# Weighted sum of the values: all 128 queries stationary in one load instead of two column tiles of 64

## The chip, the core and the metric

The kernel runs on one core of a Trainium2 chip. Its time is the device time in microseconds (us) of one execution; before the change the median of three runs is 3215.59 us (3212.34 to 3218.21). The engines are TensorE (PE; its loads of the stationary operand are listed apart as PEld), VectorE (DVE), ScalarE (ACT), GpSimd (POOL) and SyncE (SP), which issues the weight transfers.

## What is computed

Two transformer blocks in a row, all in float32, on 512 tokens of width 1024 (the second block also has 256 context tokens). The first block has two layers, and each has three kinds of causal attention: diff (4 heads, two softmax maps mixed into one, values 128 wide), dsa (4 heads, a top-k choice of keys, values 64 wide) and fox (4 heads with forget gates, values 64 wide). The second block has two layers with 16 heads of 64: a window attention in the first (128 tokens to each side, and the context; the context attends to itself), a global one in the second, each followed by a mixture of 32 experts. The step that the change touches is the last of each attention, cut here to one kind:

```python
p_lat, p_ctx = _joint_softmax(s_lat, s_ctx, sink)
return (jnp.einsum('bhgqk,bkhd->bqhgd', p_lat.astype(v.dtype), vb)
        + jnp.einsum('bhgqk,bkhd->bqhgd', p_ctx.astype(vc.dtype), vc))
```

## The kernel before

Queries are taken in tiles of 128 (P). One unit is one query tile with one head (window, global, diff), or with two heads or maps (fox, dsa, ctx). `make_plan` writes the order of all steps out by hand, and every engine walks the same list. In `attend`, a unit passes through five steps, spread over four turns of the loop, so that on TensorE one turn is: the scores of unit i (L945), the transposes of the probabilities of unit i-2 (L958), and the weigh of unit i-3 (L968). ScalarE does the exponentials and copies the transposed blocks from the bank TR to PT; VectorE does the maxima and, for diff, mixes the two maps. Into the turns of the first block, twelve steps "ada" (L983) a layer are slipped, matmuls with 2 stationary columns.

The weigh sums over keys, in blocks of 128 keys: `weighed` gives for each output its first column in the bank, its width and the list of value blocks. The width is 65 (64 values and a column for the sum of the probabilities), or 128 for diff. A unit has as many blocks as its key range: window 4 or 5 (two context blocks and 2 or 3 local ones), ctx 4, global 6, diff t+1 and fox and dsa 2(t+1) for query tile t = 0 to 3. The stationary operand is the transposed probabilities, PT, 128 keys by 128 queries, and the values V move through. The matmul is written as two column tiles: the loop at L967 takes 64 queries at a time (HALF_ROWS), each with its own load and its own matmul, to partitions 0 to 63 and 64 to 127 of the same bank. The weigh waits for the copies of its last transposes (tr_free) and raises pj_full or part_done with its last matmul.

The scores of most units have 64 stationary rows, in two halves of the array (form 64*128), those of fox have 128; the transposes are 128*128.

Of the kernel before, what the change touches and what calls it, by code (L numbers as in the profile page):

```python
# [16 lines left out]
P = 128  # L17
# [26 lines left out]
HALF_ROWS = P // 2  # L44
# [489 lines left out]
def build(nc, ins, out, until=99, debug=None):  # L534
# [5 lines left out]
    with ctx:  # L540
        def sb(name, words, dt=F32):
            return ctx.enter_context(nc.sbuf_tensor(name, [P, words], dt))[:, :]
# [14 lines left out]
        PT = sb("PT", 2 * 1024)  # L557
# [78 lines left out]
        RT, o = {}, 0  # L636
# [115 lines left out]
        def weighed(u):  # L752

            if u.kind == "diff":
                return [(0, P, [V1d[:, b, u.h * P:(u.h + 1) * P] for b in range(u.keys)])]
            if u.kind == "fox":
                return [(65 * m, 65, [V1f[:, b, u.h + m, :] for b in range(u.keys)]) for m in range(2)]
            if u.kind == "dsa":
                return [(65 * m, 65, [V1s[:, b, :] for b in range(u.keys)]) for m in range(2)]
            g = u.h // 4  # L760
            if u.kind == "ctx":
                return [(65 * (2 * m + u.slot), 65, [V2[:, XT_TILES + b, g + m, :] for b in range(2)]) for m in range(2)]
            return [(65 * u.slot, 65, [V2[:, b, g, :] for b in [XT_TILES, XT_TILES + 1] + u.lat])]
# [97 lines left out]
        def _(pe):  # L861
            mm, turn = nc.tensor.matmul, nc.tensor.transpose

            def pj_slot(use):
                if use >= 2:
                    pe.wait_ge(pj_free, use - 1)
                return PJ[:, use % 2, :]

            def tr_slot(use):
                if use >= 2:  # L870
                    pe.wait_ge(tr_free, use - 1)
                return TR[:, use % 2, :]
# [20 lines left out]
            for s in steps:  # L893
# [3 lines left out]
                elif s.kind == "project":  # L897
# [3 lines left out]
                    n = sum(c[1] for c in s.w.cols)  # L901
                    bank = pj_slot(s.pj)
                    w = unit_tile(s.w)
                    for c in range(DC):
                        m = mm(bank[:, 0:n], XT1[:, c, s.t * P:(s.t + 1) * P], w[:, c, 0:n], start=c == 0,  # L905
                               stop=c == DC - 1)
                    m.then_inc(pj_full, 1)
                elif s.kind == "stage_turn":
                    pe.wait_ge(stg_ready, s.stg + 1)
                    bank = tr_slot(s.tr[0])  # L910
                    base = (s.stg % 2) * 640
                    for k in range(s.count):
                        m = turn(bank[0:s.rows, k * P:(k + 1) * P], STG[:, base + k * s.rows:base + (k + 1) * s.rows],  # L913
                                 identF)
                    m.then_inc(tr_full, 1)
                elif s.kind == "forget":

                    pe.wait_ge(logf_ready, s.l + 1)
                    bank = pj_slot(s.pj)
                    for t in range(XT_TILES):  # L920
                        for j in range(t + 1):
                            m = mm(bank[:, 4 * t:4 * t + 4], triF if j == t else onesF, FT[3][:, 4 * j:4 * j + 4],
                                   start=j == 0, stop=j == t)
# [10 lines left out]
                elif s.kind == "scores":  # L934
# [8 lines left out]
                    for k, (col, n, lhsT, rhs) in enumerate(ps):  # L943
                        bank = col // 512
                        m = mm(SC[:, u.sc % 2, col:col + n], lhsT, rhs, start=all(p[0] // 512 != bank for p in ps[:k]),  # L945
                               stop=all(p[0] // 512 != bank for p in ps[k + 1:]), skip_group_check=True)
                    m.then_inc(sc_full, 1)
                elif s.kind == "turn":
# [6 lines left out]
                    for k, use in enumerate(u.tr):  # L955
                        bank = tr_slot(use)
                        for b, src in enumerate(blocks[4 * k:4 * k + 4]):
                            m = turn(bank[:, b * P:(b + 1) * P], src, identF)  # L958
                        m.then_inc(tr_full, 1)
                elif s.kind == "weigh":  # L960
                    u = s.u
                    pe.wait_ge(tr_free, u.tr[-1] + 1)
                    bank = pj_slot(u.pj) if u.slot == 0 else PJ[:, u.pj % 2, :]
                    o = (u.index % 2) * 1024
                    for col, n, vs in weighed(u):
                        for b, v in enumerate(vs):
                            for r in range(0, P, HALF_ROWS):  # L967
                                m = mm(bank[r:r + HALF_ROWS, col:col + n], PT[:, o + r:o + r + HALF_ROWS], v, start=b == 0,  # L968
                                       stop=b == len(vs) - 1)
                            o += P  # L970
                    if u.full:
                        m.then_inc(pj_full, 1)
# [2 lines left out]
                elif s.kind == "ada":  # L975
                    w_ready(pe, s.w)
                    pe.wait_ge(c_silu, 1)
                    bank = pj_slot(s.pj)
                    w = unit_tile(s.w)

                    for c in range(DC):
                        for g in range(4):
                            m = mm(bank[32 * g:32 * g + 2, 0:P], SCT[:, 2 * c:2 * c + 2], w[:, c, g * P:(g + 1) * P],  # L983
                                   start=c == 0, stop=c == DC - 1)
# [20 lines left out]
                elif s.kind == "qk_turn":  # L1005
                    q = s.s
                    pe.wait_ge(stg_ready, q.stg[-1] + 1)
                    for k, use in enumerate(s.tr):
                        bank = tr_slot(use)
# [6 lines left out]
                        for b in range(4):  # L1016
                            m = turn(bank[:, b * P:(b + 1) * P], STG[:, base + b * step:base + b * step + P], identF)
# [4 lines left out]
                elif s.kind == "route":  # L1022
                    pe.wait_ge(router_loaded, 16 * 4 * (s.l + 1))
                    pe.wait_ge(tr_free, s.tr_before)
                    bank = pj_slot(s.pj[0])
                    for t in range(s.tiles):
# [3 lines left out]
                        for c in range(DC):  # L1030
                            for r in range(0, P, HALF_ROWS):
                                m = mm(dst[r:r + HALF_ROWS], XT2[:, c, t * P + r:t * P + r + HALF_ROWS],
                                       RWT[:, c * ROUTER:(c + 1) * ROUTER], start=False, stop=c == DC - 1)
                    m.then_inc(pj_full, 1)

                    bank = pj_slot(s.pj[1])
# [5 lines left out]
                    for j in range(s.tiles):  # L1042
                        m = mm(bank[:, s.tiles * EXPERTS:(s.tiles + 1) * EXPERTS], onesB,
                               MASKB[:, j * EXPERTS:(j + 1) * EXPERTS], start=j == 0, stop=j == s.tiles - 1)
                    m.then_inc(pj_full, 1)
                    bank = pj_slot(s.pj[2])
# [3 lines left out]
                elif s.kind == "moe":  # L1050
                    T0, S0, J0 = s.tr[0], s.sc[0], s.pj[0]
                    m = units[s.base:s.base + 3 * EXPERTS]
# [87 lines left out]
                    o = over[s.l]  # L1140
# [4 lines left out]
                    with pe.Fori(0, MAX_OVER) as j:  # L1145
                        with pe.If(j < count):
# [8 lines left out]
                            for k in range(2):  # L1155
                                w = slot_tile(3 + k).rearrange("p (c n) -> p c n", c=DC)
                                for c in range(DC):
                                    x = mm(SC[:, 0, k * 512:(k + 1) * 512], XETO[:, c, :], w[:, c, :], start=c == 0,
                                           stop=c == DC - 1)
# [7 lines left out]
                            for h in range(2):  # L1167
                                for c in range(4):
                                    x = mm(PJ[:, h, :], HTDO[:, c, :], w[:, c, h * 512:(h + 1) * 512], start=c == 0,
                                           stop=c == 3)  # L1170
# [1017 lines left out]
```

## Time and profile before

| what | before |
|---|---|
| median of 3 runs | 3215.59 us |
| the profiled execution | 3218.1 us |
| its span, first to last instruction | 3216.2 us |
| mean granted TensorE clock | 0.931 |
| TensorE matmul busy | 2803.1 us, 27097 instructions |
| weight load busy | 1651.6 us, 27101 instructions |
| VectorE, ScalarE, GpSimd busy | 1150.4, 700.0, 347.9 us |
| L968 matmul | 3904 instructions, 169.4 us busy |
| L968 load | 3904 instructions, 137.1 us busy |

A busy time is the union of the instructions' durations. Matmuls are pipelined, and several may be under way at once, so the distance from one start to a later start says more than the busy time or the mean duration. A form such as "128*64 128x65 f32" reads: 128 rows by 64 columns of the array held by the stationary operand, 128 partitions by 65 moving columns, float32. The granted clock is the share of 2.4 GHz that the chip gave TensorE: 1.00 or 0.50.

### The profile page before, as it was taken

Reading aid. Unit: us, or ns where it says so; the run is one execution under the profiler, and the core shown is the slowest. Engines: PE = TensorE matmul, PEld = TensorE weight load, DVE = VectorE, ACT = ScalarE, POOL = GpSimd, SP = SyncE. Lnnn points to the kernel's source line nnn. Section 1 sums busy time; section 2 is a strip of 40 time slices with the busy share of each in tenths; the row PEclk is TensorE's granted clock in tenths of the full one; section 3 lists DMA queues with packets and bytes.
Section 4 is the critical chain, followed back from the end, with each engine's and each line's share of the span. In section 5 each row is a group of like instructions: output and inputs, shape, how many; then the busy total and the mean of one; then the engine's idle time right before and its main releaser. Section 6 shows DMA issues by size and latency. Waiting matters only on the chain.

```text
span 3216.2 us, 65150 instructions
## 1 busy us (share of the span) xinstructions
PE 2803.1 (87%) x27097; PEld 1651.6 (51%) x27101; DVE 1150.4 (36%) x2598; ACT 700.0 (22%) x1458; POOL 347.9 (11%) x617
## 2 busy tenths in 40 slices
PE   7999989998967999957999999449999499999991
PEld 4444645444634466535666666224565366666660
DVE  2572743654633245331212121256333312121213
ACT  1102511103511067311111111111564111111110
POOL 2000510002410000011010101120000101010101
PEclk9999999999988999978999999769999699999995
DMA  6113741124732000156999999541000589999983
GB/s 235 68 53 131 238 116 68 59 73 158 238 130 92 27 28 2 53 203 243 399 392 397 392 395 394 207 149 53 1 2 26 211 342 397 394 395 394 395 332 127
DMA packets 157979, 643.97 MB, mean 200 GB/s; under 512 B 20437, under 2 KB 25104, under 8 KB 141440
## 3 DMA queue, kind: packets, MB, share of 16 engines
q1 hardware_dynamic: 114624, 517.59, 42.1%
q0 software_dynamic: 43200, 124.24, 11.3%
q8 instruction: 106, 1.74, 0.2%
q14 instruction: 49, 0.40, 0.0%
HBM read 589.73 MB, written 52.03 MB: 200 GB/s over the span
## 4 chain that ended last, share of the span: by engine, by line
PE 47%; DVE 4%; DMA 2%; issue 2%; ACT 2%; POOL 1%; POOLq 0%; ACTq 0%; DVEq 0%
PE SC L1080 14%; PE SC L1086 7%; PE PJ L1109 7%; PE PJ L885 6%; PE PJ L1117 4%; PE SC L945 2%; PE PJ L968 2%; PE TR L958 2%; PE TR L1066 1%; ACT PT L137 1%; DVE PR L137 1%; PE TR L1096 1%; DVE TMP L137 1%; DMA PR<-y_rows,SMI 1%; DVE G L137 1%
## 5 line engine op out<-in xcount | busy, mean ns | idle before, releaser
L885 PE MATMUL PJ<-WR,XT 128*128 128x512 f32 x1088 | 485.1, 603 | 12.4 <-issue 10.8
L905 PE MATMUL PJ<-WR,XT 128*128 128x512 f32 (+2 forms) x1152 | 478.0, 572 | 1.5 <-ACT XT L137 0.8
L137 ACT ACTIVATE PT<-TR 128x512 f32<-128x512 f32 (+3 forms) x384 | 177.9, 494 | 1131.9 <-PE TR L1096 956.3
L905 PEld LDWEIGHTS PJ<-WR,XT 128*128 128x128 f32 x1152 | 217.3, 192 | 242.5 <-issue 217.6
L885 PEld LDWEIGHTS PJ<-WR,XT 128*128 128x128 f32 x1088 | 207.6, 194 | 259.2 <-issue 259.2
L137 DVE TENSOR_TENSOR PR<-G 128x384 f32<-128x384 f32 x64 | 35.7, 558 | 796.6 <-ACT G L137 796.6
L137 DVE COPY XT<-PJ 32x256 f32<-32x256 f32 (+1 forms) x384 | 195.9, 510 | 144.4 <-PE PJ L1109 114.4
L1080 PE MATMUL SC<-WR,XT 128*64 128x256 f32 x2112 | 243.7, 384 | 0.0
L137 DVE TENSOR_REDUCE SM<-SC 128x1 f32<-128x768 f32 (+6 forms) x208 | 173.7, 835 | 181.1 <-PE SC L945 174.2
L1080 PE MATMUL SC<-QK,XT 128*64 128x256 f32 x1984 | 226.2, 381 | 0.0
L880 PE MATMUL TR<-KF,G 128*128 128x128 f32 x320 | 60.2, 348 | 161.2 <-DVE G L137 155.2
L945 PE MATMUL SC<-QK 64*128 64x512 f32 (+7 forms) x512 | 188.5, 531 | 10.1 <-ACT PR L137 10.1
L1080 PEld LDWEIGHTS SC<-WR,XT 128*64 128x64 f32 x2112 | 150.0, 138 | 86.4 <-issue 15.5
L137 ACT ACTIVATE PR<-SC,SM 128x256 f32<-128x256 f32 (+5 forms) x288 | 182.0, 650 | 33.6 <-DVE SM L137 24.7
L1080 PEld LDWEIGHTS SC<-QK,XT 128*64 128x64 f32 x1984 | 139.8, 137 | 79.6 <-issue 12.3
L968 PE MATMUL PJ<-V,PT 128*64 128x65 f32 (+1 forms) x3904 | 169.4, 233 | 0.7 <-DVE XS L137 0.6
L958 PE MATMUL TR<-KF,PR 128*128 128x128 f32 x976 | 149.8, 283 | 8.8 <-DVE PR L137 8.4
L968 PEld LDWEIGHTS PJ<-V,PT 128*64 128x64 f32 x3904 | 137.1, 138 | 35.9 <-issue 34.3
L137 ACT ACTIVATE XT<-TR 128x384 f32<-128x384 f32 (+1 forms) x228 | 118.1, 534 | 136.3 <-PE TR L1066 92.3
L137 ACT ACTIVATE QK<-TR 128x512 f32<-128x512 f32 (+4 forms) x100 | 54.5, 561 | 417.3 <-PE TR L913 296.2
L2129 POOL DMA_DIRECT2D y_rows<-XT x64 | 35.0, 547 | 999.1 <-DVE XT L137 982.9
L958 PEld LDWEIGHTS TR<-KF,PR 128*128 128x128 f32 x976 | 106.3, 143 | 66.4 <-ACT PR L137 42.8
(188 smaller groups left out, 3047.0 us busy)
## 6 DMA issues: line engine op xcount, KB each, us to landing
WR<-in_w_gate_dram SPq DMA_DIRECT2D x34, 2048.0 KB, 8.5
QK<-in_w_down_dram SPq DMA_DIRECT2D x34, 2048.0 KB, 14.1
WR<-in_w_up_dram SPq DMA_DIRECT2D x32, 2048.0 KB, 8.4
QK<-in_w_up_dram SPq DMA_DIRECT2D x32, 2048.0 KB
QK<-in_w_gate_dram SPq DMA_DIRECT2D x30, 2048.0 KB, 8.4
WR<-in_w_down_dram SPq DMA_DIRECT2D x30, 2048.0 KB, 14.3
WR<-in_w_ada_dram SPq DMA_DIRECT2D x24, 2048.0 KB, 8.0
WR<-in_w_in_dram SPq DMA_DIRECT2D x14, 2048.0 KB, 8.0
```

The lines of the kernel that those rows point to most:

```text
L137: return lambda *a, **k: Signal(make(*a, **k), self)
L880: m = turn(bank[:, k * P:(k + 1) * P], src[:, c * P:(c + 1) * P], identF)
L885: m = mm(dst[:, 0:n], xt[:, c, t * P:(t + 1) * P], w[:, c, 0:n], start=c == 0, stop=c == DC - 1)
L905: m = mm(bank[:, 0:n], XT1[:, c, s.t * P:(s.t + 1) * P], w[:, c, 0:n], start=c == 0, stop=c == DC - 1)
L945: m = mm(SC[:, u.sc % 2, col:col + n], lhsT, rhs, start=all(p[0] // 512 != bank for p in ps[:k]), stop=all(p[0] // 512 != bank for p in ps ...
L958: m = turn(bank[:, b * P:(b + 1) * P], src, identF)
L968: m = mm(bank[r:r + HALF_ROWS, col:col + n], PT[:, o + r:o + r + HALF_ROWS], v, start=b == 0, stop=b == len(vs) - 1)
L1080: mm(bank[CAP_A * h:CAP_A * (h + 1), k * 512:k * 512 + 256], XET[par][:, c, 0:CAP_A], w[:, c, 256 * h:256 * (h + 1)], start=c == 0, stop=c ...
L1086: x = mm(bank[CAP_B * q:CAP_B * (q + 1), k * 512 + 256:k * 512 + 384], XET[par][:, c, CAP_A:CAP], w[:, c, P * q:P * (q + 1)], start=c == 0 ...
L1109: x = mm(PJ[CAP_A * h:CAP_A * (h + 1), use % 2, :], HTD[r % 2][:, o:o + CAP_A], w[:, c, h * 512:(h + 1) * 512], start=c == 0, stop=c == 3)
L1117: x = mm(PJ[CAP_B * q:CAP_B * (q + 1), use % 2, 0:256], HTD[r % 2][:, o:o + CAP_B], w[:, c, q * 256:(q + 1) * 256], start=c == 0, stop=c == 3)
L2129: dma(dst, YR[r % 2][0:CAP]).then_inc(y_stored[r % 2], 16)
```

## The change

The loop over the two halves is gone: one call with all 128 columns of PT stationary, whose result goes to all 128 partitions of the bank. Order of blocks, start and stop, and the semaphores stay.

```diff
                     o = (u.index % 2) * 1024
                     for col, n, vs in weighed(u):
                         for b, v in enumerate(vs):
-                            for r in range(0, P, HALF_ROWS):
-                                m = mm(bank[r:r + HALF_ROWS, col:col + n], PT[:, o + r:o + r + HALF_ROWS], v, start=b == 0,
-                                       stop=b == len(vs) - 1)
+                            m = mm(bank[:, col:col + n], PT[:, o:o + P], v, start=b == 0, stop=b == len(vs) - 1)
                             o += P
                     if u.full:
                         m.then_inc(pj_full, 1)
```

## Rows read from the trace of the kernel before

**Rows 1.** The page, part 1: busy us (share of the span) x instructions.

```profile
PE 2803.1 (87%) x27097; PEld 1651.6 (51%) x27101; DVE 1150.4 (36%) x2598; ACT 700.0 (22%) x1458; POOL 347.9 (11%) x617
```

**Rows 2.** Table of stretches: late first-block attention, window and ctx, global.

```profile
core 0: us, PE busy (x) PEld busy (x) DVE busy (x) ACT busy (x) POOL busy (x), PEclk, DMA share, GB/s
338.00:406.00 68.00, 67.17 (x1108) 47.21 (x1110) 50.49 (x127) 40.23 (x104) 34.64 (x70) 1.00 0.74 252
...
1140.00:1309.00 169.00, 165.87 (x2182) 113.32 (x2180) 91.45 (x254) 118.65 (x238) 0.00 (x0) 1.00 0.01 2
2281.00:2455.00 174.00, 172.01 (x2179) 110.79 (x2178) 67.55 (x91) 113.67 (x194) 0.00 (x0) 1.00 0.01 2
```

**Rows 3.** Waits of TensorE, us in total, times, longest: 338 to 406, 2270 to 2456.

```profile
PE TR L958 <- DVE PR L137: 1.5, 1, 1.5
...
PE SC L945 <- ACT PR L137: 1.8, 1, 1.8
```

**Rows 4.** Groups by form over the whole span, the two of L968 on TensorE.

```profile
L968 PE MATMUL PJ<-V,PT 128*64 128x65 f32 x3584 | 144.3, 228 | 0.1
...
L968 PE MATMUL PJ<-V,PT 128*64 128x128 f32 x320 | 25.5, 290 | 0.6 <-DVE XS L137 0.6
```

**Rows 5.** Timeline of TensorE (start us, us, what): window attention, 4 blocks.

```profile
1142.84 0.61 PE L958 MATMUL TR<-KF,PR 128*128 128x128 f32 x4
1143.38 0.69 PE L968 MATMUL PJ<-V,PT 128*64 128x65 f32 x16
1144.00 0.48 PE L945 MATMUL SC<-V,QK 64*128 64x256 f32 x1
```

**Rows 6.** Timeline of TensorE: global attention, a unit of 6 blocks.

```profile
2284.57 0.92 PE L968 MATMUL PJ<-V,PT 128*64 128x65 f32 x24
2285.42 0.48 PE L945 MATMUL SC<-V,QK 64*128 64x256 f32 x1
```

**Rows 7.** Timeline of TensorE: first block, diff with 4 blocks, fox with 8.

```profile
382.23 1.09 PE L968 MATMUL PJ<-V,PT 128*64 128x128 f32 x16
383.26 1.93 PE L983 MATMUL PJ<-WR,SM 128*2 128x128 f32 x64
...
386.83 1.15 PE L968 MATMUL PJ<-V,PT 128*64 128x65 f32 x32
387.92 0.70 PE L945 MATMUL SC<-QK 64*128 64x512 f32 x2
```

**Rows 8.** Timeline at 81 and 296 us, and the page's mean load: 128*128 f32.

```profile
81.51 2.31 PEld L922 LDWEIGHTS PJ<-SM,KF 128*128 128x128 f32 x20 [0.18 <-issue]
...
296.73 0.66 PE L945 MATMUL SC<-QK 128*128 128x128 f32 x4
297.23 0.27 PE L945 MATMUL SC<-KB 128*128 128x128 bf16 x2
...
L905 PEld LDWEIGHTS PJ<-WR,XT 128*128 128x128 f32 x1152 | 217.3, 192 | 242.5 <-issue 217.6
```

**Rows 9.** Timeline of TensorE: transposes, then matmuls of the same form.

```profile
2231.83 0.60 PE L1017 MATMUL TR<-KF,STG 128*128 128x128 f32 x4
2232.27 7.03 PE L885 MATMUL PJ<-WR,XT 128*128 128x512 f32 x16
```

**Rows 10.** Timeline of TensorE at the granted clock 0.50.

```profile
301.24 1.06 PE L945 MATMUL SC<-QK 128*128 128x128 f32 x4
302.09 0.42 PE L945 MATMUL SC<-KB 128*128 128x128 bf16 x2
...
329.18 1.14 PE L968 MATMUL PJ<-V,PT 128*64 128x65 f32 x16
330.24 3.59 PE L983 MATMUL PJ<-WR,SM 128*2 128x128 f32 x64
```

**Rows 11.** Table of stretches, columns as in rows 2: two with their granted clock.

```profile
314.00:327.00 13.00, 10.36 (x143) 7.14 (x141) 9.86 (x31) 5.48 (x19) 9.25 (x19) 1.00 0.82 276
...
1406.80:1420.00 13.20, 13.14 (x216) 12.40 (x216) 0.00 (x0) 0.00 (x0) 0.00 (x0) 0.50 1.00 401
```

## The prediction

> **What bounds the kernel now.** I read the page first: TensorE is busy 87% of the span [rows 1]. That is a mean over many stages, so the next view is the table of stretches, for the only places where L968 runs: the attention of the two first-block layers (one of them shown), then the window and the global attention of the second block [rows 2]. TensorE is busy 67.2 of 68, 165.9 of 169 and 172.0 of 174 us there at the full clock, 2.4 GHz, while VectorE has at most 51, 91 and 68 us and ScalarE 40, 119 and 114. The table of waits confirms it: in the whole global attention the scores wait once, 1.8 us, and in the late part of a first-block layer a transpose waits once, 1.5 us [rows 3]. So in these stretches every nanosecond of issue time on TensorE is a nanosecond of the span, both ways; the transfers are at 1% in the two second-block stretches, and no weight is being waited for.
>
> Busy time is no good for the price, as matmuls overlap each other. I take start-to-start times from the timeline instead.
>
> **What is removed and added.** The groups by form give 3584 recorded matmuls with 65 moving columns and 320 with 128 [rows 4]. One f32 matmul call is recorded as two (two passes), and a block of 128 keys has two calls, one per column tile; so 3584/4 = 896 blocks with 65 columns and 320/4 = 80 with 128. By the plan the 896 are: window 32 units of 4 blocks and 32 of 5, ctx 16 of 4, global 64 of 6 (736 blocks), and fox/dsa, in each of two layers, 4 units each of 2, 4, 6, 8 blocks (160). The 80 are diff, 16 units a layer of 1 to 4 blocks. After the change a block is two passes, each a load of 128 columns and a matmul with a 128-column stationary: half the instructions.
>
> *Price of a block before.* From the start of a weigh to the start of what follows: 0.62 us for 4 blocks [rows 5], 0.85 for 6 [rows 6], 1.09 for 8 [rows 7]. That is 0.117 per block (1.09 - 0.62 over 4) plus 0.15. So the two tiles work side by side: 0.058 us for a pass of both.
>
> *Price of a block after.* No row shows a 128x128 f32 stationary with 65 columns, so I bound it by its neighbours. With 4 moving columns, 20 such loads last 2.31 us from the first start to the last end; with one load's 0.19 us off, (2.31 - 0.19)/19 = 0.112 us each [rows 8]. With 128 columns 4 passes take 0.50 us from their start to the next start, 0.125 each, with the first load not hidden in it [rows 8]; transposes, 128 columns through a 128x128 form too, follow each other at 0.44/4 = 0.11 [rows 9]. 65 columns lie between these: the load is the bound and the stream hides under it. I take 0.112, so 0.224 per block against 0.117. From below, the price would be 0.058 if a 128-column load cost what the two 64-column ones do now; from above 0.112 + 0.054 = 0.166 if load and stream did not overlap (0.054 being 65/128 of a stream that is taken as 0.107, just under the 0.11). Both ends are far from the rows, and are rivals below.
>
> *The handover.* Before, transposes to weigh is a change of the array's form: 4 transposes to the weigh take 0.54 us [rows 5], where 4 transposes to a matmul of the same 128x128 form take 0.44 [rows 9]. After the change the weigh has the transposes' form, so 0.10 is saved per unit. The change of form from the weigh to 64-row scores stays, with the same 0.15 tail.
>
> *Per unit* with B blocks of 65 columns: after, 0.112(2B - 1) + 0.15 = 0.224B + 0.04; before, 0.117B + 0.15; less the 0.10 handover, the difference is 0.107B - 0.21. That is 0.00 for 2 blocks, 0.22 for 4, 0.325 for 5, 0.43 for 6, 0.65 for 8.
>
> *Second block.* Window 32 x 0.22 + 32 x 0.325 = 17.4; ctx 16 x 0.22 = 3.5; global 64 x 0.43 = 27.5. Together 48.4 us, all on the path.
>
> *First block.* Fox and dsa: 4 x (0.22 + 0.43 + 0.65) = 5.2 a layer, 10.4 in all; about 1.5 of it falls into waits on VectorE like that of [rows 3]. Diff: a weigh of 4 blocks takes 1.03 us now [rows 7]; after, 7 x 0.112 + 0.107 + 0.10 = 0.99, and with the handover the unit saves 0.14. Here two tiles streaming 128 columns gain nothing over one, as the stream and the load both take 0.107 to 0.112. About 10 units a layer stand clear of waits: -2.8. Net 10.4 - 1.5 - 2.8 = 6.1 us.
>
> *Half clock.* Each of the four attention stretches starts with a few microseconds at 1.2 GHz. There a pass of a 128x128 stationary takes 0.21 us (0.85 for 4), while a weigh of 4 blocks takes 1.06 in column tiles [rows 10]; after, 7 x 0.213 + 0.25 = 1.74. A unit there loses about 0.55 instead of 0.22. With one to three units per stretch that adds 2 us.
>
> *Sum:* 48.4 + 6.1 + 2 = 56.5 us. The profiled execution took 3218.1 us (span 3216.2), so it would be 3274.6. The median of the three runs is 2.5 lower, which would give 3272. I say 3274.
>
> *What costs nothing.* The half of the instructions that goes away: 32 of them are started in 1.09 us now, 0.034 each [rows 7], so at 0.112 each the issue is no bound. Bank use, semaphores and the number of increments are unchanged. ScalarE and VectorE get more slack. The weights for the next stage are not delayed by the longer attention, since the transfers are idle in it already (share 0.01 in both second-block stretches) [rows 2].
>
> **The rivals.**
> *A, faster: a full load costs no more than the two halves.* If the 128 columns went in at the speed at which the two 64-column loads do now (0.058 a pass), blocks would cost the same and only handover and the first, exposed load would be saved: 0.10 + 0.06 per unit. Some 190 units outside waits give -30 us, 3188. The point from which it decides: the change is neutral at a pass of about 0.08. Against it are the 20 loads at 0.112 [rows 8]; nothing in the trace speaks for it but that two tiles do load in parallel.
> The Trainium skill, "TensorE: Matmul & The Clock Gate", section Back-to-back issue gap, gives about 81 ns for each load-and-matmul pair at 128 columns in a sustained stream. By it, as an estimate, 1792 passes of 65 columns would take 0.031 less each than in my sum, and the whole would come out at about +1 us, no change. The trace disagrees for f32: 0.112 [rows 8].
> *B, no change.* The mechanism would be that half of a load is taken side by side with the other, a pass half-way between the two prices of the rows, (0.058 + 0.112)/2 = 0.085: 56.5 - 1792 x 0.027 = +8, 3226, and at 0.080 exactly the old time, 3218. Same evidence against; the price would have to depend on the 65 columns in a way that neither 4 nor 128 show.
> *C, load and stream in series.* At 0.166 a pass the 1792 passes add another 97 us: 3371. Against it: 128-column passes at 0.11 to 0.125 already have a 0.107 load and a 0.107 stream, so they overlap.
> *D, the clock.* The weigh would stream 0.054 of every 0.112 us instead of nearly all, and the clock could be dropped, or come back later. For: one long stretch of short matmuls between loads, at 1406.8 to 1420, is at 0.50 throughout although TensorE is busy 13.1 of 13.2 us. Against: 314 to 327 kept the full clock with TensorE busy 10.4 of 13 us [rows 11]. Scores and transposes, which stream solidly, come between the weighs. Each 10 us at half clock cost about 5. Mild, a later recovery at each start: +5 to +15, 3280 to 3290. Wholly at half clock in the two second-block stretches (343 us): over +300, 3600.
> *E, the drain stays at the handover:* 0.10 on 208 units, +20, 3295.
> *F, the change does not do what it says:* 128x128 f32 calls elsewhere are recorded as two passes just so, without any split by columns. Left at nil.
>
> **How the numbers follow.** Forecast with its own spread 86%: 3274, within 3258 (a pass of 0.109 and less at the starts, -8; more swallowed by waits, -4; another -4 of spread between executions) and 3295 (mild D or E). Beyond that: D strong 5%, C 3%, A 3%, B 3%. The range 3256 to 3298 holds the forecast, mild D and E, and leaves out some 14%; the unknown price of a pass is bound so tightly from both sides that it needn't reach A or C. One measurement of this kernel can tell 0.2%, 6.4 us, from no change. Faster 3%, same 3%, slower 94%.
>
> **What the profile would show.** L968 would have 1952 matmuls, form 128*128, with starts 0.112 apart. A global unit would have a weigh of 1.38 instead of 0.85 us, and 4 transposes to the weigh 0.44 instead of 0.54. The window stretch (1140 to 1309) grows by 21 us, the global one by 27. Everything after merely shifts, and the granted clock in these stretches stays 1.00. I am wrong if the pass is not between 0.105 and 0.12, if the clock falls within a stretch, or if TensorE turns out to wait for ScalarE there.

## The result

The changed kernel takes 3277.09 us (median of four runs, 3273.26 to 3277.57), where the kernel before takes 3214.64 (also four, one more than in the table above). The ratio is 1.0191, with a 95% interval of 1.0173 to 1.0208, that is +56 to +67 us. The forecast was 3274, within 3256 to 3298. The profiled execution took 3273.26 us (span 3271.4), 55.2 more than the one before; it is the lowest of its four, the spans of the other three are 3274.8 to 3275.7.

The page of the changed kernel, part 1, the clock of part 2 and the group of the weigh (now L967) from part 5:

```profile
PE 2856.1 (87%) x25145; PEld 1743.2 (53%) x25149; DVE 1150.3 (35%) x2598; ACT 699.4 (21%) x1458; POOL 346.6 (11%) x617
...
PEclk9999999998978999978999999669999799999995
...
L967 PE MATMUL PJ<-V,PT 128*128 128x65 f32 (+1 forms) x1952 | 246.5, 273 | 0.5 <-DVE XS L137 0.3
...
L967 PEld LDWEIGHTS PJ<-V,PT 128*128 128x128 f32 x1952 | 238.1, 194 | 1.2 <-issue 0.6
```

Half of the instructions are gone (1952 for the 3904 of [rows 4]), TensorE's total fell by the same 1952 against [rows 1], and yet it is busy 53 us longer. The busy times of VectorE, ScalarE and GpSimd stand within 1.3 us of what they were.

The table of stretches of the changed kernel (columns as in [rows 2]): late first-block attention, window and ctx, global.

```profile
346.00:410.00 64.00, 63.31 (x804) 48.67 (x804) 44.37 (x112) 36.78 (x93) 31.03 (x63) 1.00 0.74 255
...
1150.00:1330.00 180.00, 177.92 (x1406) 139.92 (x1405) 87.15 (x240) 113.50 (x227) 0.00 (x0) 1.00 0.01 1
...
2310.00:2505.00 195.00, 193.07 (x1355) 142.95 (x1354) 66.60 (x90) 110.28 (x188) 0.00 (x0) 1.00 0.00 1
```

TensorE is still the bound (63.3 of 64, 177.9 of 180, 193.1 of 195 us) at the full clock. It also waits for nothing new. Its waits in the global attention, us in total, times, longest, answer to [rows 3]:

```profile
PE SC L945 <- ACT PR L137: 1.8, 1, 1.8
```

**Where the time went.** I measure each attention from its first scores to the transposes of its output that end it, as here for the global one, first before, then after:

```profile
2270.88 0.79 PE L945 MATMUL SC<-V,QK 64*128 64x256 f32 x1 [0.75 <-ACT V L137]
...
2455.81 0.66 PE L880 MATMUL TR<-KF,G 128*128 128x128 f32 x4 [0.84 <-DVE G L137]
```

```profile
2297.70 0.79 PE L945 MATMUL SC<-V,QK 64*128 64x256 f32 x1 [0.75 <-ACT V L137]
...
2510.27 0.77 PE L880 MATMUL TR<-KF,G 128*128 128x128 f32 x5 [0.83 <-DVE G L137]
```

| us from first scores to last transposes | before | after | difference |
|---|---|---|---|
| first block, layer 0 | 115.1 | 119.3 | +4.2 |
| first block, layer 1 | 116.7 | 120.8 | +4.1 |
| window and ctx | 178.6 | 199.1 | +20.5 |
| global | 184.9 | 212.6 | +27.7 |
| all the rest of the span | 2620.9 | 2619.6 | -1.3 |

A difference is taken from the start of the first row to the start of the second, so the global one is 2455.81 - 2270.88 = 184.9 us before. The four attentions carry 56.5 us, and the rest of the span takes 1.3 back.

The timeline of TensorE in the changed kernel, a window unit with 4 blocks and a global one with 6, to be read against [rows 5] and [rows 6]:

```profile
1161.73 0.61 PE L958 MATMUL TR<-KF,PR 128*128 128x128 f32 x4
1162.17 1.00 PE L967 MATMUL PJ<-V,PT 128*128 128x65 f32 x8
1163.11 0.48 PE L945 MATMUL SC<-V,QK 64*128 64x256 f32 x1
...
2321.17 1.45 PE L967 MATMUL PJ<-V,PT 128*128 128x65 f32 x12
2322.55 0.48 PE L945 MATMUL SC<-V,QK 64*128 64x256 f32 x1
```

Four transposes hand over to the weigh after 0.44 us instead of 0.54; the weigh then takes 0.94 instead of 0.62 us, and 1.38 instead of 0.85. The loads show why. The weigh's loads in the same global unit:

```profile
2321.06 1.42 PEld L967 LDWEIGHTS PJ<-V,PT 128*128 128x128 f32 x12
```

With the last load's 0.19 us off, (1.42 - 0.19)/11 = 0.112 us from load to load, the price that [rows 8] showed for 4 moving columns.

In the first block, fox with 8 blocks and diff with 4, against [rows 7]:

```profile
388.07 1.90 PE L967 MATMUL PJ<-V,PT 128*128 128x65 f32 x16
389.90 1.13 PE L945 MATMUL SC<-QK 64*128 64x512 f32 x4
...
392.28 1.06 PE L967 MATMUL PJ<-V,PT 128*128 128x128 f32 x8
393.26 1.93 PE L981 MATMUL PJ<-WR,SM 128*2 128x128 f32 x64
```

1.83 us for 1.09 with 65 columns, but 0.98 for 1.03 with 128.

### The profile page after: what moved, and what is told of

The parts are those of the page before. It is cut to its first block, busy times and chain, and to the rows that moved or that the text cites. A ratio compares the mean times of both kernels' runs of the same rounds, so it can differ in the third digit from the quotient of the medians.

```text
span 3271.4 us, 61246 instructions
## 1 busy us (share of the span) xinstructions
PE 2856.1 (87%) x25145; PEld 1743.2 (53%) x25149; DVE 1150.3 (35%) x2598; ACT 699.4 (21%) x1458; POOL 346.6 (11%) x617
## 4 chain that ended last, share of the span: by engine, by line
PE 47%; DVE 4%; DMA 2%; issue 2%; ACT 2%; POOL 1%; POOLq 0%; ACTq 0%; DVEq 0%
PE SC L1078 14%; PE SC L1084 7%; PE PJ L1107 7%; PE PJ L885 5%; PE PJ L1115 4%; PE PJ L967 3%; PE SC L945 2%; PE TR L958 2%; PE TR L1064 1%; ACT PT L137 1%; DVE PR L137 1%; PE TR L1094 1%; DVE TMP L137 1%; DMA PR<-y_rows,SMI 1%; DVE G L137 1%
## 5 line engine op out<-in xcount | busy, mean ns | idle before, releaser
L137 ACT ACTIVATE PT<-TR 128x512 f32<-128x512 f32 (+3 forms) x384 | 177.8, 493 | 1185.6 <-PE TR L1094 956.2
L967 PE MATMUL PJ<-V,PT 128*128 128x65 f32 (+1 forms) x1952 | 246.5, 273 | 0.5 <-DVE XS L137 0.3
L137 DVE COPY XT<-PJ 32x256 f32<-32x256 f32 (+1 forms) x384 | 195.9, 510 | 144.4 <-PE PJ L1107 114.3
L967 PEld LDWEIGHTS PJ<-V,PT 128*128 128x128 f32 x1952 | 238.1, 194 | 1.2 <-issue 0.6
L880 PEld LDWEIGHTS TR<-KF,G 128*128 128x128 f32 x320 | 47.9, 178 | 177.2 <-DVE G L137 163.1
```

The source lines that it names most:

```text
L137: return lambda *a, **k: Signal(make(*a, **k), self)
L880: m = turn(bank[:, k * P:(k + 1) * P], src[:, c * P:(c + 1) * P], identF)
L967: m = mm(bank[:, col:col + n], PT[:, o:o + P], v, start=b == 0, stop=b == len(vs) - 1)
```

## The experiments

The theory: the full form is bound by its 128-column load, 0.112 us a pass. In column tiles each tile loads and streams beside the other, so a pass costs the longer of a 64-column load and the stream. A change of the array's form costs 0.1 us. The rivals: load and stream in series, a price by number of loads, an effect of the clock or of the second block alone.

**One block of the network at a time, and diff alone.** Two kernels that choose the form by the kind of unit. The first:

```diff
-                            for r in range(0, P, HALF_ROWS):
-                                m = mm(bank[r:r + HALF_ROWS, col:col + n], PT[:, o + r:o + r + HALF_ROWS], v, start=b == 0,
+                            rows = P if u.kind in ("diff", "fox", "dsa") else HALF_ROWS
+                            for r in range(0, P, rows):
+                                m = mm(bank[r:r + rows, col:col + n], PT[:, o + r:o + r + rows], v, start=b == 0,
                                        stop=b == len(vs) - 1)
```

> The full 128-column form in the first block only (diff, fox, dsa); window, ctx and global stay in two column tiles. Theory (each unit pays 0.107 us per block of 65 columns and gets 0.21 back, and the units simply add up): the trace of the changed kernel has its two first-block attentions 4.2 and 4.1 us longer than before, so +8 us on the kernel before, about 3223, and the window and global attention stay at 178.6 and 184.9 us. Rival (the loss is not a sum over units but comes with the second block's clock, or is taken back later): the time stands at 3215 within noise, or the second-block stretches move too.

Measured: 3225.34 against 3216.77, ratio 1.0024 (1.0014 to 1.0033), +8.6 us. Its first-block attentions take 119.8 and 120.7 us, window and global 177.8 and 184.9. The costs of the units add up by stretch, and nothing is added in the second block. The window's 177.8 for 178.6 comes with 3.4 us at half clock instead of 6.8.

The second has `rows = P if u.kind == "diff" else HALF_ROWS`.

> The full form for diff alone, whose matmuls have 128 moving columns; all units of 65 columns stay in column tiles. Theory: one tile streams 128 columns in 0.11 us and so do two side by side, so the blocks cost the same in both forms and the unit keeps the 0.1 us of the form change that falls away between transposes and weigh, plus 0.05 of a first load that can now be taken ahead: -0.12 to -0.14 us on some 20 units that stand clear of waits, -2.5 us, about 3212.5. Rival (full form costs more whatever the width): +1 to +3 us.

Measured: 3216.74 against 3216.77, ratio 0.9995 (0.9986 to 1.0004). The expected -2.5 us lies inside the interval, and so does nothing at all: the time doesn't tell. The timeline tells for a unit of 4 blocks, with its transposes; the transposes of such a unit in the kernel before come first, and its weigh follows at 382.23 [rows 7]:

```profile
381.26 1.04 PE L958 MATMUL TR<-KF,PR 128*128 128x128 f32 x8
...
380.60 1.04 PE L958 MATMUL TR<-KF,PR 128*128 128x128 f32 x8
381.48 1.06 PE L969 MATMUL PJ<-V,PT 128*128 128x128 f32 x8
382.47 1.80 PE L984 MATMUL PJ<-WR,SM 128*2 128x128 f32 x57
```

Eight transposes hand over to the weigh after 0.88 us, where it was 0.97, and the weigh takes 0.99 us, where [rows 7] have 1.03. The first-block attentions are 0.6 and 0.4 us shorter than before (114.5 and 116.3). The rival, a full form that costs more at any width, falls by these rows: at 128 columns it costs a little less.

**Wider values.** Window and global units move 128 columns instead of 65, once in tiles, once in the full form:

```diff
-            return [(65 * u.slot, 65, [V2[:, b, g, :] for b in [XT_TILES, XT_TILES + 1] + u.lat])]
+            return [(65 * u.slot, P, [V[:, 65 * (4 * b + g):65 * (4 * b + g) + P] for b in [XT_TILES, XT_TILES + 1] + u.lat])]
```

> As the kernel before (two column tiles), but window and global units move 128 columns of V instead of 65 (the extra columns land where later units overwrite them, or where nobody reads). Theory (in tiles a pass costs the longer of a 64-column load, 0.053, and the stream; 65 columns 0.058, 128 columns 0.109): 672 blocks x 0.10 = +68 us on the kernel before, about 3283; a global unit's weigh 1.46 instead of 0.85 us. Rival (a pass costs by its loads and their number, not by its stream): unchanged, 3215.

> As the changed kernel (128 columns stationary), with the same 128 moving columns in window and global. Theory (the full form is bound by its 128-column load, 0.112 a pass, and the stream hides under it up to about its length): nothing added per block, only the last stream's longer tail, 0.053 x 128 units = +7 us on the changed kernel, so some +63 to +69 on the kernel before, 3278 to 3284, level with or below the widened tiles, as the load's price has stopped mattering. Rival (load and stream partly in series, the 0.112 being their sum): +0.05 on each of 1344 passes, +67 us more, 3350.

Measured: tiles 3286.32 (ratio 1.0217, 1.0201 to 1.0233), full 3284.62 (1.0208, 1.0192 to 1.0223), before 3216.77. So +69.6 for the tiles, where +68 was expected, and +67.9 for the full form. A global unit in tiles:

```profile
2321.31 0.87 PE L958 MATMUL TR<-KF,PR 128*128 128x128 f32 x6
2322.11 1.53 PE L969 MATMUL PJ<-V,PT 128*64 128x128 f32 x24
2323.57 0.48 PE L945 MATMUL SC<-V,QK 64*128 64x256 f32 x1
```

and in the full form:

```profile
2320.36 1.42 PEld L969 LDWEIGHTS PJ<-V,PT 128*128 128x128 f32 x12
2320.46 1.50 PE L969 MATMUL PJ<-V,PT 128*128 128x128 f32 x12
2321.90 0.48 PE L945 MATMUL SC<-V,QK 64*128 64x256 f32 x1
```

In tiles twice the columns cost 0.61 us a unit (1.46 for 0.85). In the full form they cost 0.06 (1.44 for 1.38), as the longer tail of the last stream would, and the 12 loads take the same 1.42 us as with 65 columns, 0.112 from load to load. Load and stream in series would have made it 0.63 (12 x 0.053). So the tiles are ahead only while the stream is short: with 128 moving columns it takes as long as a full load, and nothing of the advantage is left.

**One tile only.** The second half of the queries is left out of the loop: `for r in (0,):`.

> The kernel before with the second column tile left out: only queries 0 to 63 of each tile get their weighted sum, the other 64 rows are left out of the computation, so its time is that of half the work. Theory (the two tiles load and stream truly side by side, at 0.007 us from each other): a pass stays at 0.053 to 0.058 us and the kernel at 3205 to 3216, no less than 10 us below before. Rival (the two tiles take turns, 0.029 each): a pass falls to 0.03, 896 blocks x 2 x 0.029 = -52 us, about 3165.

Measured: 3263.70 against 3216.05, ratio 1.0143 (1.0120 to 1.0166), 48 us above the range expected, and yet its four attentions take 116.8, 115.5, 177.3 and 186.1 us, within 1.7 us of before and 0.4 in sum. A global unit:

```profile
2300.49 0.91 PE L968 MATMUL PJ<-V,PT 128*64 128x65 f32 x12
2301.33 0.48 PE L945 MATMUL SC<-V,QK 64*128 64x256 f32 x1
```

0.84 us with half of the matmuls, 0.85 with all of them [rows 6]. The second tile is free at this width; they don't take turns. The 48 us lie outside the attentions (the rest of the span is 2667.8 us for 2620.9), at the other end of the kernel, in groups that the kernel before doesn't run (from the groups of its last 120 us):

```profile
L1158 PE MATMUL SC<-QK,XT 128*128 128x512 f32 x32 | 15.4, 645 | 1.3 <-ACT XT L137 1.3
...
L1151 PE MATMUL TR<-KF,XT 128*128 128x128 f32 x8 | 2.0, 428 | 21.5 <-DMA XT<-h_rows,SMI 21.5
```

This is the branch for tokens beyond an expert's 96 places. That it runs here is what the rows show; that it runs because the missing half of the attention changes the routing of the tokens is the likely reason, which no run tests. The whole time of a kernel with other data doesn't compare here; its stretches do.

**Four tiles.** Quarters of 32 queries for the 65-column matmuls, diff in the full form: `rows = P if u.kind == "diff" else P // 4`.

> 65-column matmuls in four column tiles of 32 queries, diff in the full form. Theory (in tiles the load is a matter of the tile's own columns, and the tiles run side by side): the load falls to 0.027 per pass, but the stream of 65 columns stays 0.054, so a pass stays at 0.058, and only the first load of a unit, which nothing hides, is 0.02 to 0.03 shorter: -0.02 x 176, -2 to -5 us with what diff gives, 3212 to 3216. Rival (each load or start has a price of its own of 0.015 us or more): 4 starts take longer than 0.058, e.g. 0.08 a pass, +40 us, 3255.

Measured: 3214.16 against 3216.05, ratio 0.9989 (0.9980 to 0.9999), -1.9 us on the medians. A global weigh:

```profile
2300.34 0.89 PE L969 MATMUL PJ<-V,PT 128*32 128x65 f32 x48
2301.16 0.48 PE L945 MATMUL SC<-V,QK 64*128 64x256 f32 x1
```

0.82 us for 48 matmuls, where 24 took 0.85 and 12 in the full form 1.38. So the number of starts costs nothing down to 0.017 us a start, and the rival of a price per load falls. Its time is a tenth of a per cent below the kernel before, at the edge of what these runs can tell, and diff in the full form is part of that.

**The price of the full load.** The changed kernel with 96 of 128 stationary columns for every 65-column matmul; queries 96 to 127 of each tile get no weighted sum:

```diff
-                            m = mm(bank[:, col:col + n], PT[:, o:o + P], v, start=b == 0, stop=b == len(vs) - 1)
+                            q = P if n == P else 96
+                            m = mm(bank[0:q, col:col + n], PT[:, o:o + q], v, start=b == 0, stop=b == len(vs) - 1)
```

> The changed kernel with 96 of the 128 stationary columns for every matmul of 65 columns: queries 96 to 127 of each tile are left out of the computation. The form stays 128x128, the moving columns stay 65. As another routing of the experts may follow from the missing rows, it is read by its attention stretches, not by its whole time. Theory (the load is bound by its columns, 0.107 for 128, with 0.005 on top): a pass takes 0.080 + 0.005 = 0.084 to 0.085, a global unit's weigh 11 x 0.085 + 0.15 = 1.08 instead of 1.38, and the global stretch 212.6 - 64 x 12 x 0.027 = 192 us. That is the price of a pass at which the form would have been worth as much as the tiles. Rival (a load of the full form has one price, 0.112, however many columns it holds): pass 0.112, stretch 212.6.

Measured: window stretch 182.4 and global stretch 195.9 us, for 199.1 and 212.6 in the changed kernel. The global one is 4 us above the expectation; of that about 2 are the clock, which stayed at half for 13.7 us at its start instead of 10.2 (with diff alone in the full form the same 13.7 us went with a global stretch of 186.9 us for 184.9), and about 2 a slip in the expectation, which took the gain on all 12 passes of a unit, while the first load is hidden under the transposes and only 11 gain (64 x 0.027 = 1.7). A global unit:

```profile
2322.72 1.12 PEld L968 LDWEIGHTS PJ<-V,PT 128*96 128x96 f32 x12
2322.83 1.16 PE L968 MATMUL PJ<-V,PT 128*96 128x65 f32 x12
2323.92 0.48 PE L945 MATMUL SC<-V,QK 64*128 64x256 f32 x1
```

1.09 us for 1.38, 0.29 less over 11 passes: 0.026 per pass, where a quarter of 0.107 is 0.027. From load to load it is (1.12 - 0.19)/11 = 0.085 us. With the same moving side and fewer columns to load the pass is shorter by that share, so the load is the bound.

**The price of a change of form.** The changed kernel with the last block of each 65-column output in two tiles: `rows = HALF_ROWS if b == len(vs) - 1 and n == 65 else P`, and then the same for window and global units alone.

> The changed kernel, but the last block of every output with 65 columns goes back to two column tiles, the others keep the full form. It prices the form change by itself. Theory: the block saves 0.107 us, but the array changes form once more inside the unit (0.10) and the tile's first load is not hidden (0.05), so a window, ctx or global unit pays about +0.04 on the changed kernel; fox, dsa and ctx, with two outputs, change form up to three times more. Together +10 to +20 us on the changed kernel, 3287 to 3297. Rival (a change of form costs nothing, what counts is the price of the passes alone): 240 last blocks x 0.107 = -26 us on the changed kernel, 3251.

Measured: 3305.32 against 3216.05, ratio 1.0276 (1.0251 to 1.0300). That is +89 us on the kernel before where the changed kernel has +62, so +27 on the changed one, 7 us above the +20 at which the expected range ends. A window unit with 4 blocks and fox with 8:

```profile
1160.88 1.05 PE L969 MATMUL PJ<-V,PT 128*128 128x65 f32 x10
1161.86 0.48 PE L945 MATMUL SC<-V,QK 64*128 64x256 f32 x1
...
391.05 2.13 PE L969 MATMUL PJ<-V,PT 128*128 128x65 f32 x20
393.10 1.13 PE L945 MATMUL SC<-QK 64*128 64x512 f32 x4
```

The window unit pays 0.98 for 0.94, the expected 0.04: a block that saves 0.107, and about 0.15 for the change of form and the load that it leaves open, together. Fox pays 2.05 for 1.83, with three additional changes of form. In the profiled execution the four attentions (123.8, 124.2, 205.3 and 222.6 us) are 24.1 us longer than in the changed kernel and the rest of the span 4.1. Of the 10.0 in the global one, 64 units at 0.04 make 2.6. Of the other 7.4 most lie at its start, in the table of stretches:

```profile
2315.60:2339.40 23.80, 22.01 (x78) 13.01 (x75) 5.75 (x6) 8.76 (x13) 0.00 (x0) 0.50 0.00 1
```

In this execution TensorE stayed at half clock for 23.8 us there, busy 22.0 of them, before the clock came back. In the changed kernel and in the one before it was 10.2 us; 13.6 us more at half speed are worth about 7. Without them the attentions are some 17 us longer, inside the +10 to +20 expected. The 4.1 us outside them, and why the median lies another 4 us above this execution, stay open.

> The changed kernel with the last block in two column tiles only for window and global units, which have one output each and so change form once more, not three times. Before this, with fox, dsa and ctx too, the kernel lost 28 us on the changed one: the window unit's weigh was 0.04 longer as expected, but in the global stretch TensorE stayed at half clock for 24 us instead of 10. Theory (form changes alone): 128 x 0.043 = +5.5 us on the changed kernel, 3283, with the global stretch at 215 us and the clock back after some 10 us. Rival (the mixed form delays the return of the clock in its own right): the long half clock at the start of the global stretch is there again, stretch 220 us or more, 3290 or more.

Measured: 3282.97 against 3214.59, ratio 1.0214 (1.0197 to 1.0231), +68.4 where the changed kernel has +62.5, so +5.9 on the changed one where +5.5 was expected. The global stretch is 215.7 us long, with its first 10.2 us at half clock:

```profile
2300.00:2310.20 10.20, 7.66 (x23) 3.23 (x20) 2.87 (x3) 4.00 (x5) 0.00 (x0) 0.50 0.00 0
```

So in this execution a tiled last block in window and global did not delay the clock. Why it came late with fox, dsa and ctx changed too stays open; I didn't try it further.

## Why the prediction was right, and where it wasn't

*TensorE bounds the four attentions.* Right: they became 56.5 us longer and the span 55.2, and the waits stood as they were.

*A pass costs 0.112 us.* Right, and this was the term that carried the forecast. It came from 20 loads with 4 moving columns elsewhere in the kernel. That the load is the bound was shown by 96 columns (0.026 less), that the stream hides behind it by 128 moving columns (0.112 still).

*The handover saves 0.10.* Right: 0.44 for 0.54 us.

*Per unit and second block.* 0.94, 1.38 and 1.83 us came for 4, 6 and 8 blocks, as 0.224B + 0.04 gives to within 0.01. The sum of 48.4 us stands against 20.5 + 27.7 = 48.2. In its parts it was 20.9 and 27.5.

*First block.* Mis-sized: 6.1 us plus its half of the 2 us of half clock was forecast, 8.3 came. I had taken off 1.5 us for waits on VectorE and 2.8 for diff. Diff's units did become 0.05 + 0.1 shorter, but with diff alone in the full form the two attentions became only 1.0 us shorter, not 2.8, in an execution with 2.2 us more at half clock in them, which is worth about 1.1. So 2.8 was 0.7 to 1.8 too much. How the rest divides between waits and half clock no run separates.

*Half clock, +2 us.* Not to be seen in the second block by itself: the window stretch had 3.4 us at half clock after and 6.8 before. Two kernels with the window in tiles and 3.4 us at half clock took 177.8 us for 178.6, so that gave 0.8 back; without it the window's difference would be 21.3, as 20.9 and a quarter of this term give. How long the clock stays at half differs even where a stretch runs the same code, and the prediction had no term for that.

*The total.* 56.5 us forecast, 55.2 between the profiled executions, 62.5 between the medians. The profiled execution of the kernel before lay 3.5 us above its median of four and that of the changed kernel 3.8 below, which makes up the 7 us; what the other executions spent them on, no trace shows. That the four attentions add up to the very 56.5 of the forecast is luck: the first block came 1.2 us dearer than its terms with its share of half clock, the second 1.2 cheaper.

*The rivals.* A and B (cheaper full loads) fall by the 0.112 that the changed kernel shows. My time for B was too low, as I took the gain on all 1792 passes, while by my own price of a unit, with its 2B - 1 passes, only 1616 gain: at 0.085 a pass that is 56.5 - 1616 x 0.027 = +13 us, where I gave +8. The kernel with 96 columns, whose pass is 0.085, measured +16 (ratio 1.0032 to 1.0064), and its four attentions are 14.3 us longer than before. So 0.085 is not the neutral price that the expectation of that run called it; it would be 0.112 - 56.5/1616 = 0.077 rather than 0.080. C (in series) falls by the widened full form; by the same count its 97 us should have been 87. D (clock) did not come in the profiled execution of the changed kernel: 10.2 us at half clock at the start of the global attention as before, mean clock 0.933 for 0.931. E (the drain stays) falls by the 0.44.

The Trainium skill's 81 ns for a load-and-matmul pair at 128 columns ("TensorE: Matmul & The Clock Gate", section Back-to-back issue gap) doesn't hold for this f32 stream. The pair takes 112 here with 128 moving columns as with 65. The estimate that the prediction worked out from the 81 ns, +1 us, would with 1616 passes be +6.

The Trainium skill's page "TensorEngine Tiling (Array Packing)", section When to Use Tiling, would tile columns for a stationary side of at most 64. Here it had 128, and two tiles of 64 still won, as they halve the load of each pass and both load at once (0.84 us with one tile, 0.85 with two). What decides here is how short the moving side is against the load.

## What to carry to other kernels

A stationary operand of 128 f32 columns has a price of its own, 0.112 us a pass here; if far fewer columns move through it, try splitting it into column tiles, which load side by side, and don't count instructions. At 65 moving columns two tiles saved 0.107 us per block of keys; at 128 there was nothing left to save, and widths between were not measured. Entering and leaving the tiled form cost about 0.21 us a unit against the full form, so by these prices a unit of 2 blocks gains nothing from tiles and longer ones do. The nearest way to such a price is a group of the same kernel with the same stationary shape and hardly any moving columns, read from start to start.

## What had not been expected

Leaving out half of every weigh made the kernel 48 us longer, by a branch for tokens at its far end. An experiment that changes the data is read by its stretches. And at the start of the global attention the clock stayed at half for 10.2 us in the profiled execution of the changed kernel as before, for 13.7 in four of the other kernels and 23.8 in one; between the shortest and the longest that is worth about 7 us, with no cause that these runs show.
